# Gate products spaced by other products, two weight pieces split by ScalarE and VectorE, one output product later

## What was changed

In chunk 0 the six gate products stand in three pairs, with a part of the products of `recurrent(2, 1)` behind each pair; in chunks 1 to 3 one more step of the value product stands between the second and the third pair. The first two pieces are rounded by ScalarE and their rests taken by VectorE in halves of 1024 columns, at given steps of the attention, where GpSimd did both in quarters. Output product 3 of the recurrence's half goes behind the sums of the second norm.

```diff
-EARLY_PARTS = 4
+EARLY_PARTS = 2
...
-            pool.wait_ge(lru_done, LC)
-            pool.wait_ge(yg_done, LC)
-            for i in range(EARLY_RAWS):
-                pool.wait_ge(ff_in[raw_slot(i)], raw_value(i))
-                for part in range(EARLY_PARTS):
-                    n = slice(part * SPAN, (part + 1) * SPAN)
-                    nc.gpsimd.tensor_copy(ff_hi[i][:, n], ff_raw[raw_slot(i)][:, n]).then_inc(early_hi, 1)
-                    pool.wait_ge(early_hi, EARLY_PARTS * i + part + 1)
-                    nc.gpsimd.tensor_tensor(ff_lo[i][:, n], ff_raw[raw_slot(i)][:, n], ff_hi[i][:, n].bitcast(F32),
-                                            ALU.subtract).then_inc(early_lo, 1)
...
+            def early_round(i, part):
+                n = slice(part * 2 * SPAN, (part + 1) * 2 * SPAN)
+                act.wait_ge(ff_in[raw_slot(i)], raw_value(i))
+                if i == 0 and part == 0:
+                    act.wait_ge(lru_done, LC)
+                    act.wait_ge(yg_done, LC)
+                nc.scalar.copy(ff_hi[i][:, n], ff_raw[raw_slot(i)][:, n]).then_inc(early_hi, 1)
+
             softmax_exp(0)
             for s in range(H + 1):
                 if s < H:
                     softmax_exp(s + 1)
                 if s == 4:
                     middle_root(0)
+                if s == 5:
+                    early_round(0, 0)
+                    early_round(0, 1)
+                if s == 7:
+                    early_round(1, 1)
                 if s in (2, 4, 7):
                     shares_out(s // 2 - 1)
...
                 turned_a(s)
+                if s == 6:
+                    early_round(1, 0)
...
+            def early_rest(i, part):
+                n = slice(part * 2 * SPAN, (part + 1) * 2 * SPAN)
+                dve.wait_ge(early_hi, EARLY_PARTS * i + part + 1)
+                nc.vector.tensor_tensor(ff_lo[i][:, n], ff_raw[raw_slot(i)][:, n], ff_hi[i][:, n].bitcast(F32),
+                                        ALU.subtract).then_inc(early_lo, 1)
...
                 if s == STREAM_AT + 1:
                     stream_out()
+                if s in (6, 8):
+                    early_rest(s // 2 - 3, 0)
+                    early_rest(s // 2 - 3, 1)
...
-            def recurrent(c, g):
+            def recurrent(c, g, ks=range(KC)):
...
-                for k in range(KC):
+                for k in ks:
...
-                last.then_inc(xr_done, 1)
+                if ks.stop == KC:
+                    last.then_inc(xr_done, 1)
...
                 gate_products(c, 0, 2)
-                value_half(u, 0)
-                gate_products(c, 2, 2 * G)
-                value_half(u, 1)
-
-            gate_products(0, 0, 2 * G)
-            recurrent(2, 1)
+                value_part(u, range(0, 4))
+                gate_products(c, 2, 4)
+                value_part(u, range(4, 5))
+                gate_products(c, 4, 2 * G)
+                value_part(u, range(5, KC))
+
+            gate_products(0, 0, 2)
+            recurrent(2, 1, range(0, 1))
+            gate_products(0, 2, 4)
+            recurrent(2, 1, range(1, 2))
+            gate_products(0, 4, 2 * G)
+            recurrent(2, 1, range(2, KC))
             recurrent(2, 2)
...
                     out_part(2, 0)
-                    out_part(3, 0)
                 if s in (2, 4, 7):
                     pair_values(s // 2 - 1)
...
             mix_sums(1)
-            for j in range(5, KC):
+            for j in (3, 5, 6, 7):
                 if j == KC - 1:
                     pe.wait_ge(mix_ms, 2)
                 out_part(j, 0)
```

More of the change, by code:

```diff
@@ L1562, in turn_forgets, with value_part @@
                 last.then_inc(c_turned, 1)
-            def value_half(u, half):
+            def value_part(u, ks):
                 r, at = unit_rows(u), unit_cols(u)
-                if half == 0:
+                if ks.start == 0:
                     pe.wait_ge(wv_lo, KC)
@@ L1572, in value_half @@
                         pe.wait_ge(xr_read, 2 * G + (u + 1 if u < 3 else u))
-                for k in range(4 * half, 4 * half + 4):
+                for k in ks:
                     last = split(psum[0:r, value_bank(u), :], x_hi[:, k, at], x_lo[:, k, at], wa_hi[:, k, :], wa_lo[:, k, :],
                                  k == 0, k == KC - 1)
-                if half == 1:
+                if ks.stop == KC:
                     last.then_inc(v_done, 1)
             def value_unit(u):
-                value_half(u, 0)
-                value_half(u, 1)
+                value_part(u, range(KC))
             def gates_and_values(c, u):
                 gate_products(c, 0, 2)
-                value_half(u, 0)
-                gate_products(c, 2, 2 * G)
-                value_half(u, 1)
-            gate_products(0, 0, 2 * G)
-            recurrent(2, 1)
+                value_part(u, range(0, 4))
[9 more added lines that the diff above has]
+            recurrent(2, 1, range(2, KC))
             recurrent(2, 2)
```

## What the kernel has to compute

```python
h = rms_norm(x, ln1)
q, k, v, f, xr, yg = split(h @ w_in)
attn = fox_attend(q, k, v, ...)                 # 8 heads
xc = causal_conv(xr)
r = sigmoid(xc @ w_ga + b_ga)                   # gate products, block diagonal
i = sigmoid(xc @ w_gx + b_gx)
hs = rg_lru(xc, r, i)                           # recurrence over all positions
lru_out = gelu(yg) * hs
mixed = concat([rms_norm(attn, g_ao), rms_norm(lru_out, g_lo)])
x = x + mixed @ w_out                           # output products
x = x + square(relu(rms_norm(x, ln2) @ w_up)) @ w_down
```

## Baseline

| what | value |
|---|---|
| time, median of 2 runs | 378.83 us (377.64 to 380.03) |
| the profiled execution's own time | 377.2 us |
| its span, slowest core | 375.4 us |
| cores' spans | 370.3 to 375.4 us |
| busy: PE, DVE, ACT, POOL | 366.9, 269.9, 203.7, 101.2 us |
| chain that ended last | PE 94%, DVE 3%, ACT 1%, issue 1% |
| granted TensorE clock, 100 to 180 us | 1.00 |
| granted TensorE clock, 280 to 320 us | 0.81 |
| POOL's roundings (L598) and rests (L600) of the first two pieces | from 221.2 to 236.8 us |
| ACT idle before its copy at 234.36 us / before its softmax at 238.90 us | 3.53 / 1.42 us |
| DVE idle before its copy at 243.02 us / before its product at 248.36 us | 3.49 / 2.71 us |
| one whole piece rounded by ACT (L853), mean | 1909 ns |
| one whole rest by DVE (L1341), mean | 2290 ns |
| MLP pieces issued from 229.1 to 265.6 us, time to landing | least 5.5, median 11.0, most 19.8 us |

### Its profile

The page is one execution under the profiler, slowest core; times in us unless marked ns, Lnnn a source line. Parts: engine busy times, 40 slices in busy tenths (PEclk is TensorE's granted clock), DMA queues, the critical chain, the costliest instruction groups (busy, mean ns, idle before and its releaser), DMA issues.

```text
span 375.4 us, 6535 instructions; the slowest of 8 cores (370.3 to 375.4 us)
## 1 busy us (share of the span) xinstructions
PE 366.9 (98%) x2660; PEld 326.3 (87%) x2660; DVE 269.9 (72%) x417; ACT 203.7 (54%) x295; POOL 101.2 (27%) x84
## 2 busy tenths in 40 slices
PE   8999999999999999999999999999999999999996
PEld 8788886799999878888798577799999999999995
DVE  2898164649999288099785649639798898887973
ACT  4973124424475274475475624446687878656631
POOL 2000296548500000000003049200276676400000
PEclk9989999999999999999988999999988888899999
DMA  7992014102200420000299943650999999999401
GB/s 173 315 307 92 2 57 120 65 0 64 81 18 0 168 72 14 2 0 1 68 293 346 354 158 114 182 155 2 307 311 331 342 332 296 305 293 297 138 2 31
DMA packets 14928, 58.26 MB, mean 155 GB/s; under 512 B 2697, under 2 KB 4489, under 8 KB 9906
## 3 DMA queue, kind: packets, MB, share of 16 engines
q1 hardware_dynamic: 14898, 57.84, 48.7%
HBM read 56.64 MB, written 1.20 MB: 154 GB/s over the span
## 4 chain that ended last, share of the span: by engine, by line
PE 94%; DVE 3%; ACT 1%; issue 1%; ACTq 0%
PE psum L1789 19%; PE psum L1402 14%; PE psum L1404 13%; PE psum L1403 13%; PE psum L1795 9%; PE psum L1724 4%; PE psum L1611 3%; PE psum L1671 2%; PE psum L1644 2%; PE psum L1410 2%; PE psum L1736 2%; PE psum L1693 2%; PE psum L1429 2%; PE psum L1657 1%; PE psum L1478 1%; PE psum L1649 1%
## 5 line engine op out<-in xcount | busy, mean ns | idle before, releaser
L1341 DVE TENSOR_TENSOR ff_lo<-ff_raw,ff_hi 128x2048 bf16<-128x2048 f32 x30 | 68.4, 2290 | 10.0 <-ACT ff_hi L853 9.9
L853 ACT CAST ff_hi<-ff_raw 128x2048 fp32r<-128x2048 f32 x30 | 57.2, 1909 | 14.2 <-PE psum L1795 14.2
L606 POOL TENSOR_TENSOR u_s<-u_t,u_s 128x288 fp32r<-128x288 f32 x16 | 40.9, 2558 | 47.0 <-ACT u_s L891 47.0
L1402 PE MATMUL psum<-wa_hi,x_hi 128*128 128x512 f32 x128 | 51.9, 406 | 0.0
L1404 PE MATMUL psum<-wa_hi,x_lo 128*128 128x512 f32 x128 | 51.2, 400 | 0.0
L1403 PE MATMUL psum<-wa_lo,x_hi 128*128 128x512 f32 x128 | 51.1, 399 | 0.0
L1789 PE MATMUL psum<-h_s,ff_hi 128*128 128x288 f32 x256 | 41.9, 322 | 0.1
L1789 PE MATMUL psum<-u_s,ff_hi 128*128 128x288 f32 x256 | 39.9, 305 | 0.0
L1789 PEld LDWEIGHTS psum<-h_s,ff_hi 128*128 128x128 f32 x256 | 38.3, 215 | 0.4 <-DVE h_s L1345 0.4
L1789 PEld LDWEIGHTS psum<-u_s,ff_hi 128*128 128x128 f32 x256 | 35.3, 192 | 0.0
L1402 PE MATMUL psum<-x_hi,wb_hi 128*128 128x352 f32 (+1 forms) x96 | 31.6, 329 | 0.0
(11 more groups left out here) (267 smaller groups left out, 741.4 us busy)
## 6 DMA issues: line engine op xcount, KB each, us to landing
ff_raw<-in_wu SPq DMA_DIRECT2D x16, 1024.0 KB, 11.1
ff_raw<-in_wd SPq DMA_DIRECT2D x16, 1024.0 KB, 7.3
wo<-in_wo SPq DMA_DIRECT2D x4, 1024.0 KB, 21.8
x_raw<-in_xt SPq DMA_DIRECT2D x5, 520.0 KB, 9.4
raw<-in_wk SPq DMA_DIRECT2D x8, 256.0 KB, 7.6
raw<-in_wxr SPq DMA_DIRECT2D x8, 256.0 KB, 2.8
raw<-in_wv SPq DMA_DIRECT2D x8, 256.0 KB, 2.6
wq<-in_wq SPq DMA_DIRECT2D x1, 2048.0 KB, 8.4
```

Of the source, the lines that this page charges most:

```text
L606: nc.gpsimd.tensor_tensor(u_s[:, at, 1, :], u_t[:, p % 2], u_s[:, at, 0, :].bitcast(F32), ALU.subtract).then_inc(u_ready, 1)
L853: nc.scalar.copy(ff_hi[i % 4][:], ff_raw[raw_slot(i)][:]).then_inc(ff_rounded, 1)
L1341: nc.vector.tensor_tensor(ff_lo[i % 4][:], ff_raw[raw_slot(i)][:], ff_hi[i % 4][:].bitcast(F32), ALU.subtract).then_inc(ff_split, 1)
L1402: nc.tensor.matmul(out, hi, r_hi, start=first, stop=False)
```

## On the chip

The edit saved 0.69% of the run time.

| | before | after |
|---|---|---|
| time, median | 377.14 us (11 runs) | 374.91 us (12 runs) |
| ratio, 95% interval | | 0.9931 (0.9913 to 0.9949) |
| span of the profiled execution, slowest core | 375.4 us | 372.4 us |
| spans of the cores | 370.3 to 375.4 us | 370.7 to 372.4 us |

The kernel became 0.7% faster, 2.2 us between the medians. With more runs the median of before is 377.14 us, not the 378.83 us of its first two.

A forecast was written before the change was run, and what follows sets the result against it. TensorE, busy in 98% of the span, was taken as the bound. Gains of 2.2 and 1.2 us sum to 3.4 us, some perhaps lost to its clock: from 378.83 to 375.8 us, range 373.0 to 379.2 us.

The forecast's parts named there:

- The gates: Gate products: five TensorE pauses for ScalarE's tanh, 0.43 us each, filled by moved products; 2.2 us gained.
- at most 0.2 lost: Gate products: of the 2.2 us gained there, at most 0.2 us would be lost.
- The attention: Attention's end: two TensorE waits of 0.79 and 0.71 us go, a new one may come; net 1.2 us gained.
- The wait for the first norm: Attention's end: TensorE's 0.79 us wait goes, as the norm comes over 1 us earlier without GpSimd's work.
- output product 3 filled the second: Attention's end: output product 3, about 1.1 us, moved behind the sums, fills TensorE's second wait of 0.71 us.
- the new wait for VectorE's copy: Attention's end: TensorE may wait some 0.3 us for VectorE's copy of the transposed probabilities.
- The clock: Middle of the MLP: some of the gain may be given back through a lower TensorE clock, 0.81 there before.
- The late pieces: Before the MLP: slots released some 10 us later, piece 3 lands after about 257 us, MLP starts late; about 381 us.
- The roundings: First two pieces on ScalarE: an estimated 0.95 us each, in idle stretches of 3.5 and 1.4 us, costing nothing.
- the rests: First two pieces on VectorE: the rests lie in idle stretches of 3.5 and 1.4 us and cost nothing.

The follow-up runs named there:

- the kernel with reordered loads: The changed kernel with the loads of pieces 4 and 5 issued ahead of those of pieces 2 and 3; no time can be given.
- the two kernels made to part them: Changed kernel, pieces 4 and 5 loaded ahead of 2 and 3: no time; kernel before, pieces 3 to 5 loaded later: 370.73 us, ratio 0.9991.

## Review

### Why the prediction was nearly right, and where its steps failed

**Main cause of the measured outcome.** The change takes away TensorE's waits in two places, and on the chip where it was timed (the first; variants of the kernel ran on a second one) part of that is lost again to TensorE's clock. Removing the five pauses between gate products starts the query products 2.0 us earlier (mean of the eight cores); at the start of the second norm's sums the lead is 2.7 us (about 1.0 us of it because output product 3 now stands behind them, in the place of a wait of the same cost); then the output products run at a granted clock of 0.85 and 0.81 where the kernel before had 1.00, and 1.3 us are gone, so that the MLP starts 1.4 us earlier. On the slowest core the lead is 2.1 us at the first scores and 2.2 us at the MLP; the times fell by 2.2 us, from 377.14 to 374.91 us. The control is the second chip, where the clock stays at 1.00 in this stretch: from the norm sums to the MLP it is 15.6 us there with and without the change (first chip: 15.8 before, 17.0 after), the 96 output products take 11.93 us instead of 13.40, and the changed kernel has a ratio of 0.987 instead of 0.9931.

**The gates (forecast 2.2 us, of which at most 0.2 lost).** The size held: 2.0 us on the first chip, and 2.1 us on the second with the gates spaced alone. What failed is "at most 0.2 lost". I looked only at TensorE and took the rest of the way for slack. With TensorE 2 us earlier, the recurrence and the queries' norm on VectorE and ScalarE set the start of the attention: TensorE waits 0.8 to 1.1 us on the first chip and 1.3 us on the second for ScalarE's squares of the queries, a wait that the kernel before hardly had. With the gates alone only 1.0 of the 2.1 us reached the scores, and the time fell by some 1.4 us. On the first chip the mean core kept 1.3 us, but the two slowest 2.1 and 2.7 us: their clock was 0.81 from 192 to 204 us in the kernel before, and 0.89 to 0.98 from 192 to 200 us after.

**The attention (forecast 1.2 us).** The mechanism was right. The wait for the first norm went when GpSimd no longer worked beside VectorE, output product 3 filled the second (on the second chip 88 output products with that wait took 11.9 us, the 96 without it 11.9 us too), and the new wait for VectorE's copy came, 0.54 us against 0.3 forecast. The kernel before shows the cause within itself: on its cores 3 and 5 GpSimd had finished 0.3 us ahead of the four norm products, these took 1.20 and 1.19 us, and TensorE did not wait for them.

What failed is the size. It was read from one core of one execution, and the wait for the first norm is not one number. In the kernel before it was 0 to 1.5 us across the cores of the first chip; on the second, in a trace of that kernel with pieces 3 to 5 loaded later (370.73 us, against 370.93 us without this), it was 1.0 to 2.4 us on seven of eight cores. There the pieces and the output product alone brought 3.5 us (367.39 against 370.93 us), nearly three times the forecast, and 4.4 us when timed again (366.50 against 370.88 us); the mean core's span fell by 2.4 us.

Why the slowest core gained more than the mean is in part argued. On that chip four traces each have one core with a clock of 0.50 for some 3 us at the attention's end, and, the kernel with reordered loads left out, these are the four profiled cores with a mean clock of 0.995 or less. In the times, at least one such core stands in all 26 executions of the kernel before, but in only 5 of the 10 with the pieces and the output product changed.

On the first chip the mean core's way from the first scores to the MLP stayed at 61.3 us before and 61.2 us after: the gain was there at the sums and the lower clock took it.

**The clock (forecast: some given back in the middle of the MLP).** The giving back was real; its place and its size were wrong. It was in the output products, 1.3 us, where the forecast had left 0.4 us (3.4 us of gains summed, 3.0 us forecast). The MLP itself, from its first product with `ff_lo` to the end of the span, became 0.8 us shorter on the slowest core (110.6 to 109.8 us); its clock came back to 1.00 earlier (320 to 345 us: 0.96 before, 1.00 after).

**The late pieces (the way to the other side: piece 3 lands only after 257 us, the MLP starts late, 381 us).** Piece 3 landed just before 250.9 us, not after 257 us. ScalarE waited 1.22 us for it and was done at 252.8 us, when the first input of the MLP was ready: no loss, with no room to spare. The roundings took 1.0 us a half and the rests 2.35 us a pair, in idle time, as forecast.

The time was inside the range, but the gain was 2.2 us where 3.0 us were forecast (378.83 to 375.8 us), and it came by a sum whose terms were off in both directions. That 374.91 us lies so near to 375.8 us is partly luck: the time it was counted from was 1.7 us too high.

**What stays open.** Why the clock fell in the output products on the first chip. There, denser work of TensorE and the shifted transfers of pieces 3 to 5 came together, and the two kernels made to part them ran on the chip where the clock does not fall. Neither is shown to be the cause. The two traces of the first chip speak against dense work alone: from 100 to 180 us TensorE was busy for 79.1 us or more on all eight cores, with a DMA share of 0.09 to 0.11, at 1.00. Transfers do not bring it at once either: before, cores 2 and 3 kept 1.00 from 264 to 272 us with a share of 1.02.

### What to carry to other kernels

A pause of TensorE that goes is worth only what the next dependence lets through: before counting it, follow the other engines' chain to the next place where TensorE needs them (here, on the second chip, 1.3 us of a new wait took half of it). A wait that comes from two engines hindering each other should be read on all cores and over executions, not on one, and the slowest core counts. And a term that makes TensorE denser beside transfers should be priced at both clocks seen in the trace, here 1.00 and 0.81.

### What the runs showed of the hardware

- VectorE beside GpSimd: four norm products of 128x144 took 1.19 to 1.21 us without GpSimd's work and 1.79 to 3.77 us beside it, by core. The Trainium skill, "SBUF — State Buffer", section "Who interferes with whom", says that a VectorE instruction with two inputs in SBUF contends with a GpSimd instruction that reads SBUF, and that the pair of ports they share is an exclusive lock. The traces agree, with two products in the computation of that norm's root at 0.31 us alone and 1.26 and 1.38 us beside GpSimd.
- Half clock at the attention's end: in each of four traces of the second chip one core had a granted clock of 0.50 (1.2 GHz) for some 3 us. Where TensorE had waited 2.21 us for the norm before it, 16 products then took 3.87 us instead of 2.20. The wait alone does not decide it: in another trace three cores waited 2.2 to 2.4 us and kept 1.00, and with the whole change one core fell to 0.50 without such a wait.
- Two chips, one program: 377.14 and 370.93 us for the kernel before. The first grants 0.81 of the clock in several stretches, the second 1.00 in the same ones. The Trainium skill, "TensorE: Matmul & The Clock Gate", section "Seeing it yourself", describes a level of 13/16 that a current limit sets for a whole die. The level agrees with the 0.81 of the first chip. The whole die does not: in the kernel before, cores 0 and 1 had 0.81 in 264 to 272 us while cores 2 and 3 of the same die had 1.00; the measurement decides.
